# The last two expert blocks of each mixture-of-experts stage are added from on-chip rows by gated one-hot products

**Trace summary.** The page is one execution under the profiler, slowest core; times in us unless marked ns, Lnnn a source line. Parts: engine busy times, 40 slices in busy tenths (PEclk is TensorE's granted clock), DMA queues, the critical chain, the costliest instruction groups (busy, mean ns, idle before and its releaser), DMA issues. The chain is left out here.

```text
span 2270.0 us, 28982 instructions
## 1 busy us (share of the span) xinstructions
PE 2095.8 (92%) x11658; PEld 1218.6 (54%) x11658; DVE 801.5 (35%) x1734; ACT 535.4 (24%) x1229; POOL 254.3 (11%) x266
## 2 busy tenths in 40 slices
PE   7999999999999999969999898959996999989995
PEld 3446643444445577445555454548864555545552
DVE  2055325442555489452111011157745211111113
ACT  1123221022664145112212111130001212112112
POOL 0000000210111311101111111101200111111102
PEclk9999998999999999969999999979997999999998
DMA  9415243042003111259999999981134999999995
GB/s 357 143 48 186 79 165 122 32 154 74 1 1 115 75 52 73 76 225 405 426 423 424 423 422 418 417 316 45 68 149 177 366 423 424 422 424 423 423 423 203
DMA packets 101226, 545.98 MB, mean 241 GB/s; under 512 B 13424, under 2 KB 27545, under 8 KB 67146
## 3 DMA queue, kind: packets, MB, share of 16 engines
q1 hardware_dynamic: 82016, 506.22, 55.2%
q0 software_dynamic: 18592, 37.46, 4.7%
q10 hardware_dynamic: 474, 0.33, 0.1%
HBM read 538.86 MB, written 28.94 MB: 250 GB/s over the span
## 5 line engine op out<-in xcount | busy, mean ns | idle before, releaser
L847 PE MATMUL ps<-arena,ring 128*128 128x512 f32 (+8 forms) x1440 | 424.0, 453 | 9.7 <-DVE arena L2535 2.2
L1406 PE MATMUL ps<-ring,arena 128*64 128x256 f32 x3296 | 375.3, 384 | 5.8 <-ACT arena L1915 3.2
L847 PEld LDWEIGHTS ps<-arena,ring 128*128 128x128 f32 x1440 | 258.0, 193 | 164.8 <-issue 136.3
L1406 PEld LDWEIGHTS ps<-ring,arena 128*64 128x64 f32 x3296 | 233.6, 138 | 127.6 <-DMA ring<-in_moe_w_up_dram 4.4
L938 PE MATMUL ps<-ring,arena 128*128 128x512 f32 x528 | 234.3, 600 | 3.0 <-DVE arena L2303 1.3
L2660 DVE SCALAR_TENSOR_TENSOR arena<-arena,ps 128x256 f32<-128x256 f32 x78 | 32.8, 421 | 565.3 <-ACT arena L1925 565.3
L1419 PE MATMUL ps<-ring,arena 128*64 128x512 f32 x880 | 207.8, 616 | 24.4 <-DMA ring<-in_moe_w_down_dram 24.4
L1406 PE MATMUL ps<-arena 128*64 128x256 f32 x1696 | 192.6, 381 | 0.0
L3027 POOL DMA_INDIRECT assignment_rows<-arena x78 | 82.4, 1057 | 794.4 <-ACT arena L1931 765.2
L938 PEld LDWEIGHTS ps<-ring,arena 128*128 128x128 f32 x528 | 99.6, 192 | 124.9 <-issue 123.0
L1406 PEld LDWEIGHTS ps<-arena 128*64 128x64 f32 x1696 | 119.4, 137 | 60.5
(11 more groups left out here) (370 smaller groups left out, 2084.0 us busy)
## 6 DMA issues: line engine op xcount, KB each, us to landing
ring<-in_moe_w_down_dram SPq DMA_DIRECT2D x45, 2048.0 KB, 27.9
ring<-in_moe_w_up_dram SPq DMA_DIRECT2D x44, 2048.0 KB, 26.5
ring<-in_moe_w_gate_dram SPq DMA_DIRECT2D x43, 2048.0 KB, 24.2
arena<-in_moe_w_gate_dram SPq DMA_DIRECT2D x21, 2048.0 KB, 26.1
arena<-in_moe_w_up_dram SPq DMA_DIRECT2D x20, 2048.0 KB, 26.1
arena<-in_moe_w_down_dram SPq DMA_DIRECT2D x19, 2048.0 KB, 29.1
ring<-in_ada_w_dram SPq DMA_DIRECT2D x12, 2048.0 KB, 12.0
ring<-in_a_w_in_dram SPq DMA_DIRECT2D x12, 1536.0 KB, 13.9
```

The costliest lines, as they stand in the source:

```text
L847: ins = pe.matmul(dst, w, m, start=i == 0, stop=i == len(pairs) - 1)
L1406: ins = pe.matmul(ps[CAP * i:CAP * (i + 1), bank_, 256 * j:256 * (j + 1)], rows_t[:, k, :], w[:, k, 256 * i:256 * (i + 1)], start=k == 0, ...
```

**Old kernel.**

| what | value |
| --- | --- |
| device time, median of three runs | 2276.74 us (2272.88 to 2277.62) |
| profiled execution: span from its first to its last instruction | 2270.0 us |
| granted TensorE clock, mean | 0.962 of full speed |
| TensorE busy | 2095.8 us (92%) |
| VectorE busy | 801.5 us (35%) |
| ScalarE busy | 535.4 us (24%) |
| GpSimd busy | 254.3 us (11%) |
| read from memory, written | 538.86 MB, 28.94 MB |

**Computes.**

```python
gates = pg * softmax(top2 of the expert logits of the token's group)
# the 2*T (token, choice) rows are sorted by expert into blocks
hb = silu(xb @ w_gate[e]) * (xb @ w_up[e])          # 1024 -> 512
ys = hb @ w_down[e]                                  # 512 -> 1024
y  = zeros(T + 1, D).at[slot_tok].add(ys * slot_gate[:, None])
h  = layer_norm(ALPHA * h + y[:T], ln_g, ln_b)
```

**Patch.** The last two blocks (`LATE = 2`) are not scattered. Their places in `assignment_rows` are filled with zeros by two scatters early in each stage. VectorE builds for each of them a one-hot matrix (token by row of the block) that carries the gate, TensorE turns it, VectorE copies it back. The tiles are read back as soon as the scatters of the other 37 blocks have landed, into slabs and the place of the normalization's parameters. VectorE adds both gated rows (`partial`), TensorE forms the late blocks' share of each tile in PSUM (`late_sums`), and VectorE adds it (`add_late`). The branch on overflow stands before the last block, which is computed in either arm. One weight slab of the short convolution is queued ahead of the read-back instead of two, and TensorE no longer combines tiles 1 and 2.

```diff
+LATE = 2
+EARLY = NBS - LATE
...
+LATE_ID = [c for _, c in BLOCKS[EARLY:]]
...
                 if l == 0:
-                    for turn in range(first + 3 * NE, first + 3 * NE + 2):
-                        dense(turn)
+                    dense(first + 3 * NE)
...
-                sp.wait_ge(y_ready, NBS * (l + 1))
...
                 for par in range(2):
                     sp.wait_ge(yo_sent[par], SENT(l, par))
+                sp.wait_ge(zero_sent, 32 * (l + 1))
+                if l == 0:
+                    sp.wait_ge(alpha_done, 5)
+                for turn in YIN_TURNS[l]:
+                    sp.wait_ge(*consumed(turn))
                 for t in ((4, 0, 1, 2, 3), range(NT))[l]:
                     r = rows_of(t)
-                    sp.dma_start(yin[t][0:r], ya_d[l][2 * P * t:2 * P * t + 2 * r, :].rearrange("(p k) d -> p k d", k=2))\
-                      .then_inc(yin_in[t], 16)
+                    sp.dma_start(yin(l, t)[0:r], ya_d[l][2 * P * t:2 * P * t + 2 * r, :].rearrange("(p k) d -> p k d", k=2))\
+                      .then_inc(tile_in[t], 16)
...
             experts(0)
-            for t in range(5):
-                sp.wait_ge(yin_in[t], 16)
-            for turn in range(e0 + 3 * NE + 2, e1):
+            for turn in range(e0 + 3 * NE + 1, e1):
+                for i, lent in enumerate(YIN_TURNS[0]):
+                    if PREV[turn] == lent:
+                        sp.wait_ge(partial_ready, 3 + 2 * i)
                 dense(turn)
...
 # TensorE
+            def turn_late(l, i):
+
+                pe.wait_ge(late_hot_ready, LATE * l + i + 1)
+                if i == 0:
+                    pe.wait_ge(xet_copied, NPR * (l + 1))
+                else:
+                    pe.wait_ge(late_ready, LATE * l + i)
+                for t in range(5 if l == 0 else 4):
+                    r = rows_of(t)
+                    ins = pe.transpose(ps[:, t // 4, P * (t % 4):P * (t % 4) + r], late_hot[i][t][0:r, :], ident[0:r, 0:r])
+                ins.then_inc(late_turned, 1)
+
+            def last_block(l):
+
+                block_in(l, NBS - 1)
+                turn_late(l, 1)
+                block_out(l, NBS - 2)
+                block_turn(l, NBS - 1)
+                block_out(l, NBS - 1)
+
+            def late_sums(l, order):
+
+                pe.wait_ge(late_ready, LATE * (l + 1))
+                for t in order:
+                    r = rows_of(t)
+                    if l == 0 and t in (1, 3):
+                        pe.wait_ge(late_added, {1: 1, 3: 4}[t])
+                    for i in range(LATE):
+                        B = NBS * l + EARLY + i
+                        pe.wait_ge(yo_ready, B + 1)
+                        for h in range(2):
+                            s = slice(CAP * h, CAP * (h + 1))
+                            ins = pe.matmul(late_half(l, t, h), late_rows[i][t][s, 0:r], yo[B % 2][s, :], start=i == 0, stop=i == LATE - 1)
+                    ins.then_inc(late_summed, 1)
...
+            late_sums(0, (4, 0, 2))
             turn_tile(4, 4)
+            late_sums(0, (1,))
             turn_tile(4, 0)
             turn_tile(4, 1)
+            late_sums(0, (3,))
             start_early(first, 4, 0, 0, META + P)
...
             experts(1)
-            pe.wait_ge(alpha_done, 9)
-            for t in (1, 2):
...
-                ins.then_inc(summed_tile, 1)
+            late_sums(1, range(NT))
...
 # VectorE
+            def late_copy(l, i):
+
+                vec.wait_ge(late_turned, LATE * l + i + 1)
+                if l == 0:
+                    mark(vec.tensor_copy(late_rows[i][4], ps[:, 1, 0:META]))
+                vec.tensor_copy(at(M0 + D + 512 * i, 512), ps[:, 0, :]).then_inc(late_ready, 1)
+
+            def partial(l, t, between=None):
+
                 r = rows_of(t)
+                x, y = X[0:r, t, :], yin(l, t)[0:r]
                 vec.wait_ge(alpha_done, 5 if l == 0 else 9)
+                vec.wait_ge(tile_in[t], yin_landed(l, t))
                 mark(vec.scalar_tensor_tensor(x, y[:, 0, :], gates[0:r, 0, t:t + 1], x, ALU.mult, ALU.add))
                 if between:
                     between()
                 settle()
+                vec.scalar_tensor_tensor(x, y[:, 1, :], gates[0:r, 1, t:t + 1], x, ALU.mult, ALU.add).then_inc(partial_ready, 1)
+
+            def add_late(l, t, between=None):
+
+                n = COMBINED[(3 + 2 * l, t)]
+                vec.wait_ge(late_summed, n + 1 if l else (4, 0, 2, 1, 3).index(t) + 1)
+                vec.wait_ge(partial_ready, n + 1)
+                x = X[0:rows_of(t), t, :]
+                vec.tensor_tensor(x, x, tile_sum(l, t), ALU.add).then_inc(late_added, 1)
+                if between:
+                    between()
+                vec.wait_ge(late_added, n + 1)
                 if l == 0:
...
                     statistics(3, t)
...
             experts(0)
-            vec.wait_ge(y_ready, NBS)
+            partial(0, 4)
+            partial(0, 0)
+            partial(0, 1)
+            add_late(0, 4)
+            add_late(0, 0, lambda: scaled(4))
+            partial(0, 2, lambda: scaled(0))
+            add_late(0, 1)
+            partial(0, 3, lambda: scaled(1))
+            add_late(0, 2)
+            add_late(0, 3, lambda: scaled(2))
+            scaled(3)
             weights_sum(0)
...
             experts(1)
-            gates_spread()
-            combine(1, 0)
+            partial(1, 0)
+            partial(1, 1)
+            add_late(1, 0)
             tile_statistics(0)
-            tail_scale(0)
+            partial(1, 2, lambda: tail_scale(0))
+            add_late(1, 1)
             tile_statistics(1)
-            tail_scale(1)
-            combine(1, 3)
+            add_late(1, 2)
+            partial(1, 3, lambda: tail_scale(1))
+            add_late(1, 3)
             tile_statistics(3)
...
 # GpSimd, in experts(l)
+                mark(pool.memset(yo[1], 0.0))
+                settle()
+                for n in range(EARLY, NBS):
+                    scatter_rows(l, n, yo[1]).then_inc(zero_sent, 16)
...
                 for n in range(NBS):
-                    scatter(l, n)
+                    if n < EARLY:
+                        scatter(l, n)
```

More of the change, by code:

```diff
@@ L414, in build @@
         yo = [at(M0 + 5632 + 512 * i, 512) for i in range(2)]
-        yin = [at(R0 + 2 * D * i, 2 * D).rearrange("p (k d) -> p k d", k=2) for i in range(5)]
+        late_place = at(24960, 20)
+        late_one = at(24980, 10)
+        late_pick = at(24990, 10)
+        late_col = [at(25000 + 10 * i, 10) for i in range(LATE)]
+        late_hot = [[at(M0 + 512 * i + P * t, P) for t in range(NT)] + [at((R0 + 13320, 25024)[i], P)] for i in range(LATE)]
+        late_rows = [[at(M0 + D + 512 * i + P * t, P) for t in range(NT)] + [at(25152 + META * i, META)] for i in range(LATE)]
+        yo_over = at(M0 + 3072, 512)
         rw = at(R0 + 12672, 2 * DC * 36).rearrange("p (l c n) -> p l c n", l=2, c=DC)
@@ L483, in build @@
         fold_meta_set = sem("fold_meta_set")
-        x_in = [sem(f"x_in{t}") for t in range(NT)]
+        tile_in = [sem(f"tile_in{t}") for t in range(5)]
         meta_in, x_back, x1_out, x1_back = (sem(n) for n in ("meta_in", "x_back", "x1_out", "x1_back"))
@@ L517, in build @@
         yo_sent = [sem(f"yo_sent{i}") for i in range(2)]
-        yin_in = [sem(f"yin_in{t}") for t in range(5)]
         alpha_done, scale_ready = sem("alpha_done"), sem("scale_ready")
-        comb_done = sem("comb_done")
-        gate_diags, summed_tile, bank_stats, row_scaled = (sem(n) for n in ("gate_diags", "summed_tile", "bank_stats", "row_scaled"))
+        partial_ready, late_hot_ready, late_turned, late_ready, late_summed, late_added = (
+            sem(n) for n in ("partial_ready", "late_hot_ready", "late_turned", "late_ready", "late_summed", "late_added"))
+        zero_sent = sem("zero_sent")
+        bank_stats, row_scaled = (sem(n) for n in ("bank_stats", "row_scaled"))
         row_done = [sem(f"row_done{t}") for t in range(NT)]
@@ L557, in build @@
         TURNED = {k: i for i, k in enumerate((k, t) for k in range(6) for t in (ORDER_C if k == 3 else ((4,) if 2 <= k <= 4 else ()) + (0, 1, 2, 3)))}
+        LATE_TURNS = TURNED[(4, 4)]
         def taken(eng, name):
@@ L596, in turn_bank @@
         def turn_bank(n, h):
-            return ps[:, 4 + 2 * (n % 2) + h, :]
+            return ps[:, (4 if LATE_TURNS <= n < LATE_TURNS + 5 else 4 + 2 * (n % 2)) + h, :]
         def done(eng, name):
@@ L746, in seven_bank, with sent_before, yin, yin_landed @@
             return ps[:, (SEVEN * j + i + 4) % 8, 0:SH]
+        def sent_before(B):
+            return 16 * sum(b % NBS < EARLY for b in range(B % 2, B, 2))
         def SENT(l, par):
-            return 16 * ((NBS * (l + 1) + 1 - par) // 2)
+            return sent_before(NBS * (l + 1) + (par + l + 1) % 2)
+        YIN_SLOTS = [{}, {}]
+        for t in range(len(STREAM)):
+            if STREAM[t][0] == "expert":
```

(108 more changed lines are left out.)

15 lines of the change are left out of this document (1 added, 14 removed).

**Predicted.** Two places decide: the hand-over after each mixture-of-experts stage and, the larger, the end of the kernel. Sum: 2276.74 - 4.4 + 1 = 2273.3 us, range 2267.5 to 2278.5.

**Effect.** Change in run time: +0.38%.

The changed kernel took 2281.09 us (median of six), beside 2274.81 us of the kernel before (also of six; the forecast started from the first three of them, 2276.74). The medians are 6.3 us apart; the ratio on record, 1.0038 with a 95% interval of 1.0026 to 1.0051, amounts to 8.6 us, and the two profiled spans are 8.2 us apart. The changed kernel is slower, by 6 to 9 us, and lies above the range of the forecast.

The account below looks back on a forecast made before the run.

Parts of the forecast that it names:

- 4.4 us gained at the end: Kernel end: VectorE done at 2252.6 instead of 2257.5, 4.9 us; GpSimd scaling rows may take 0.5 back.
- 1 us lost behind the first mixture: After the first stage: rows about 8 us earlier, but five adds take 6.9 us of VectorE and sums stand between turns.
- the one-hot work and the zeroing scatters: Blocks before the hand-over wait for expert weights, so this work should hide there; no size given.
- a late sum was estimated at 2.9 us: After the first stage, TensorE: one sum of 4 x 512 columns, at the pace of 32 x 130 columns in 6.00 us.
- a chain alternating between engines that loses 9 us: After the first stage: sum for add and add for sum alternate worse than counted, giving 2281.3 us; slower had chance 0.13.
- VectorE's added passes as the cost: Experiments' rival behind the first stage: five adds of 1.22 us, sums up to 3.6; moving two calls gains under 1 us.
- VectorE would start as soon as the first tile is in: Kernel end: read-back loads stand right behind the weights in the same queue, so the first tile is there near 2231.1.
- the forecast counted 21.5 us: Kernel end, VectorE: eight passes of 1.28 us, four late adds, three statistics of about 1.4 us, some 1.5 us scale operations.

Follow-up runs that it names:

- all three repaired: Changed kernel with both calls moved behind the first stage, the overflow branch behind the last block, and parameters loaded behind block 37's copy: 2272.88 us, ratio 1.0003.

**Why the prediction was wrong.**

The forecast was 2273.3 us: 4.4 us gained at the end, 1 us lost behind the first mixture. Measured were 2281.09 us, beside 2274.81 before. Behind the first mixture 7.6 us were lost, at the end 1.0 us, so the forecast was 6.6 us off in the first place and 5.4 us in the second. What it took to be hidden, the one-hot work and the zeroing scatters, was hidden: between the two places the changed kernel took 678.87 us and the kernel before 678.99, and at the end VectorE still waited 2.50 us for ScalarE behind the one-hot work.

**The main cause of the loss.** From the start of block 36's down product to the first products that need all tiles the changed kernel took 69.44 us, the kernel before 61.86, and 6.9 of these 7.6 us are the order of two calls. With the late sum of tile 3 put ahead of the turn of tile 1 (a turn is the transposition of a tile on TensorE), and tile 2's scale factor written before tile 3's add, the same instructions took 62.56 us there, and the kernel 1.0007 times the kernel before instead of 1.0038. In the changed kernel the engines waited for each other in a ring: turn 1 stood still 7.05 us, the last 2.9 of them for ScalarE's copy of turn 0 alone, since the turns have one pair of banks; tile 3's sum stood behind that turn; VectorE waited 5.38 us for the sum; and tile 2's factor was written behind the add. With the factor's place alone repaired the stretch took 65.83 us, so the two halves are about equal. What the single pair of banks costs was not tried by itself; with both calls moved it stayed in place.

**The step that failed first** is the sentence "I count 1 us lost". It added up durations, and those were nearly right: a late sum was estimated at 2.9 us and took 3.3 to 3.6, an add at 1.38 us and took 1.22. It saw that the sums stand between the turns, but took no wait from that, and does not mention the single pair of banks. The forecast had named this very case as the way to be slower, a chain alternating between engines that loses 9 us, and gave a slower kernel a chance of 0.13. That its time for this case, 2281.3 us, lies beside the measured one is luck: it still counted the 4.4 us gained at the end, which did not come.

**The rival, VectorE's added passes as the cost,** falls for this place: all five adds stayed in the kernel with the two calls moved, and 0.7 us of the 7.6 was left.

**The step that failed at the end** is that VectorE would start as soon as the first tile is in, and that this would be right behind the last weights. VectorE's own work was right: from the first partial sum to the third statistics the forecast counted 21.5 us; they took 21.7 (2244.98 to 2266.68). But the first partial sum was to start 26.8 us behind the scatter of block 35 and started 33.6 us behind it (before: 39.5). The tile was in after 29.3 us, 2.5 us late; for the other 4.2 us VectorE was held by the last block, whose products TensorE ran late. Two things that the forecast did not mention came in between, and the end was 1.0 us longer instead of 4.4 us shorter.

- The parameters of the last normalization were loaded earlier, because their trigger had been the scatter of block 37, which is no longer made. They took 15.2% of the DMA engines' time just when the last weights were due. With the branch put back, loading them later made the end 4.0 us shorter (60.39 against 64.40 us), and the first partial sum came after 27.6 us, near the forecast; some 1 us of that lay ahead of the load. The Trainium skill, page "DMA: Bandwidth & Descriptors", section "Queues, rings and completion order", says that each DMA engine takes the queue rows in turn, packet by packet. That the small load got through beside the stream of weights, with 15.2% against 78.9% of the engines' time, is in keeping with it; the order of the packets is not shown.
- At the overflow branch TensorE stands still for 2.9 to 5.1 us wherever the branch stands. Before, the gap was 5.1 us long and lay in the wait for the read-back. The change took that wait away, and the branch then lay on the path: in front of the last block TensorE stood still for 4.22 and 3.05 us, and behind the first gap its clock was at the lower level, 1.2 GHz; with the branch put back behind the block it held up the late sums by 2.94 to 3.64 us, and VectorE waited 2.8 to 3.0 us for them. The Trainium skill, page "Runtime: NRT & Kernel Launch", section "Instruction fetch mechanics", says that a taken branch to a place outside the fetched window forces a fetch before the engine can go on. The traces agree: in every one of these gaps lies a packet of 16 KB in a DMA queue of instructions, and TensorE goes on 2.3 to 2.9 us after its start.

Neither of the two has a price of its own here. Moving the branch back alone gave nothing at the end (64.40 against 63.59 us), since the weights were then late, which the expectation for that run had missed. And in the kernel without two of the late sums TensorE stopped at the branch only once, and the end took 59.76 us with the early load still in place, as short as with both repaired (60.39, 59.86). Loading the parameters later with the branch in its new place was not tried.

With all three repaired the kernel took 2272.88 us beside 2272.82 before. So what the change can give here is small even with the ring of waits gone. The likely reason, not tested, is that VectorE took over work that TensorE had done while it waited: its stretch from the first sum to the third statistics took 13.7 us before (2243.80 to 2257.5) and 21.7 us in the changed kernel. Left open: how much of the last 3 us at the end a kernel without the branch would give; that was not tried.

**What to carry to other kernels.**

When work is moved into a stretch where several engines alternate, draw the order of each engine's queue and the buffers, and count the waits; the sum of the durations here missed 6.6 us of 7.6. Before taking away a wait, ask what else was hiding in it (here a gap of 5.1 us at a branch) and what was timed by it (here the load of the parameters, by a scatter that was removed). When an in-order engine gives a factor to another, write it before the step that waits for a third.

**What was not expected of the hardware.**

The gap at a branch changed with code that has nothing to do with it. In the changed kernel TensorE stood still at the branch of the second mixture for 4.22 and 3.05 us; with eight calls of products fewer in another place (16 products in the trace) it stood still once, for 4.12 us, and the end was 3.8 us shorter. The DMA queues show what happens in the gaps. In each of the two, 2221.8 to 2226.0 and 2228.4 to 2231.4 us, one packet of instructions came over queue 8 (packets, MB, share of 16 engines):

```profile
q8 instruction: 1, 0.02, 1.6%
...
q8 instruction: 1, 0.02, 2.3%
```

They started at 2223.34 and 2229.11, and TensorE went on 2.68 and 2.32 us later. All 18 such stops of more than 2.5 us at or just behind a branch, in the eight profiles of this case, have one such packet, 2.3 to 2.9 us before TensorE goes on. The second stop of the changed kernel came after nine products; with 16 products fewer ahead of it the second packet started just as long behind the first (6.0 against 5.8 us), but the products ran on without a stop. This fits a stretch of loaded code that ended after the ninth product in one kernel and later in the other; moving that edge alone was not tried. An edit far away can so move the time by as much as the edit that is being tested, and only the lengths in the trace tell the two apart.
